# Hybrid attention trunk on 8 cores: output-gate weights streamed one granule with each head, and norm weights spread over the partitions by DMAs from SBUF to SBUF

## The chip, the cores and the metric

The kernel runs on the 8 cores of one Trainium2 chip, each on its own 32 of the 256 tokens, with no exchange between cores. Every core reads all weights itself. The time is the device time of the slowest core, in microseconds (us).

## What is computed

One decoder layer in float32, model width 2048, 256 tokens:

```python
h = rmsnorm(x, g[0]); proj = h @ w_in          # 7 parts of 1024 columns
aq, ak, av, fz, iv, qz, gz = split(proj)
attn = dilated_attention(aq, ak, av, rel_bias)  # 8 heads of 128
# HGRN2, per head: decayed scores of qz against fz, applied to iv
o = o * rsqrt(mean(o*o) + eps) * hg_gain * silu(gz)   # the output gate
x = x + rmsnorm(concat(attn, hg) @ w_out, g[1])
x = x + rmsnorm(cross_attention(rmsnorm(x, g[2]), rmsnorm(mem, g[3])) @ w_co, g[4])
x = x + rmsnorm((silu(gate) * up) @ w_down, g[6])     # on rmsnorm(x, g[5]), width 5632
```

The change touches `gz` (the output gate of the HGRN2 group), `hg_gain`, and the five norm weights g[1], g[2], g[4], g[5], g[6].

## The kernel before

**Layout.** A core's 32 tokens lie four times over the 128 partitions: partitions 32j to 32j+31 (j from 0 to 3, `TILES`) hold the same tokens and the j-th quarter of the columns. `mix` [128, 4, 128] holds the two HGRN2 head groups (first half) and the two attention groups (second half).

**The weight stream.** All weights come from HBM as granules [128, 2048] of 1 MB (the last w_gate_up part in 0.75 MB). SyncE's queue (SP) issues them in one fixed order, the list `stream` (L262 on), into a ring of 11 buffers; three granules of w_out go to spare space ahead of w_av (`SPARE_AT`, L299). Before each issue SP waits for two things: that the granule which had the buffer 11 places ago was used by TensorE (L306, counter `granule_used`), and that the granule 4 places ago has landed (L309), so that about four are on the way. The issue itself stands at L311. TensorE uses the granules in the same order and counts each one up.

**The order of the first part.** `Q_BY_HEAD` = (2, 3, 3, 3, 3, 2, 0, 0) puts so many w_q granules ahead of each head's forget-gate granule w_f. The stream is: for each of 8 heads its w_q granules and one w_f (24 granules); then per head group 4 of w_k, 2 or 3 of w_gz, 4 of w_hv; then 3 more of w_gz; then 8 of w_av, 16 of w_out, and the rest. `GATE_PARTS` = (2, 3, 3) is that division of the 8 gate granules.

**TensorE's order.** `project` (L362) multiplies a w_q granule by the tokens, 8 matmuls into bank `big[0]`; w_f is 32 matmuls (L450) into `big[1]` or `big[2]`, from which ACT takes an exponential (L805, `fz_exp`). After each of the first six w_f stands one matmul with the selector `sel` [4, 128] (L461): it spreads a part of `gain_in`, four rows of 2816 numbers with all norm weights, over the 128 partitions into bank `low`, and ACT copies it to `gains` or `hg_gain` (L809). After the w_f of head 6 the queries are turned (L340) and the relative bias is laid out (L472, L356). Then come `decay_scores`, the w_k projections of the queries (L369), turns, `sum_rows` (L391), `values` (L521) with w_hv or w_av, `score` (L378), and so on for two head groups and two kinds of heads; the whole order is written out by hand in the same function.

**The gates.** `output_gates(part)` (L475 to L486) multiplies 2, 3 and 3 granules of w_gz, 16 matmuls each, into bank `mid`. It stands after `sum_rows(0)`, before `sum_rows(1)` and before `sum_rows(2)`. Since `mid` is also used for the values, DVE takes each part out (`add_gates`, L1110 to L1116): a copy, then two additions into `gate`, which is the buffer `b_own`. TensorE waits for that (`gz_summed`) before the next values. ACT then takes the exponential of -gate (L872), and DVE makes the sigmoid, multiplies by `hg_gain` and `gate`, and the product into `mix` (L1138 to L1147). ACT writes the attention groups into the second half of `mix` (`mix_attention`, L859).

**Other users of ACT's queue.** ACT issues small loads at its start (L756 to L761) and, after the w_f of heads 1 and 2, eight DMAs from SBUF to SBUF (L816): each reads one partition of `beta` (`beta_sb` in the trace) 32 times, shifted by one number each time, and writes 32 partitions of 1 KB. These lay out the relative bias in a part of `wide_t`.

```python
                if n >= RING:
                    sp.wait_ge(granule_used, ring_order[n - RING] + 1)
                if n >= RING > on_the_way(g):
                    at, turn = (n - on_the_way(g)) % RING, (n - on_the_way(g)) // RING
                    sp.wait_ge(granule_landed[at], DMA * (turn + 1))
```

Of the kernel before, what the change touches and what calls it, by code (L numbers as in the profile page):

```python
# [27 lines left out]
P = 128  # L28
# [12 lines left out]
DH = 128  # L41
# [26 lines left out]
G_K = (HEADS + DC, HEADS + DC + 2 * BC + GATE_PARTS[0])  # L68
G_GATE = (G_K[0] + BC, G_K[1] + BC, G_K[1] + 2 * BC + GATE_PARTS[1])
G_HV = (G_GATE[0] + GATE_PARTS[0], G_GATE[1] + GATE_PARTS[1])  # L70
G_AV = G_GATE[2] + GATE_PARTS[2]
# [12 lines left out]
GAIN_W = (NB,) * 5 + (HEAD_GROUPS * DH,)  # L84
# [25 lines left out]
def trunk(nc, d, beta_dram, out):  # L110
    ctx = ExitStack()
    with ctx:
# [3 lines left out]
        def sem(name):  # L116
# [12 lines left out]
        sel = sb("sel", [TILES, P])  # L129
# [30 lines left out]
        gate = b_own  # L160
        junk = q_rows
        g_row_x = early[0:1, 0:D]
        gain_in = early[0:TILES, 2048:2048 + sum(GAIN_W)]
# [31 lines left out]
        onehot_landed, sel_landed = sem("onehot_landed"), sem("sel_landed")  # L195
# [8 lines left out]
        gain_spread, gain_copied, g_x_spread, g_mem_spread = (  # L204
            sem("gain_spread"), sem("gain_copied"), sem("g_x_spread"), sem("g_mem_spread"))
# [11 lines left out]
        gz_summed, gz_exp, gate_step = sem("gz_summed"), sem("gz_exp"), sem("gate_step")  # L217
# [45 lines left out]
        for h, count in enumerate(Q_BY_HEAD):  # L263
            stream += [d["w_q"][c] for c in range(DC)][sum(Q_BY_HEAD[:h]):sum(Q_BY_HEAD[:h]) + count] + [d["w_f"][h]]
        gates = [sum(GATE_PARTS[:n]) for n in range(len(GATE_PARTS) + 1)]
# [56 lines left out]
        def _(pe):  # L322
# [1002 lines left out]
```

## Time and profile before

| what | us |
|---|---|
| median of 3 runs | 857.17 (855.71 to 858.31) |
| the profiled execution's own time | 858.0 |
| its span, first to last instruction, slowest core (core 5) | 856.2 |
| spans of the 8 cores | 850.8 to 856.2 |
| TensorE busy | 597.7 (70%) |
| VectorE (DVE) busy | 75.1 (9%) |
| ScalarE (ACT) busy | 66.9 (8%) |
| read from HBM by the core | 285.34 MB, 334 GB/s over the span |

All views are of core 5. TensorE runs with two granted clocks, 2.4 GHz (shown as 1.00) and 1.2 GHz (0.50). "DMA share" is the mean busy share of the core's 16 DMA engines. SPq, ACTq are the DMA-issuing queues of SyncE and ScalarE; q1 is the hardware queue that SP's DMAs go through and q10 the one of ACT's. Names that the trace gives: `bank` is any PSUM bank, `early` the large buffer in which `gain_in`, `gate_f`, `logf` and others lie.

### The profile page before, as it was taken

The page shows a single profiled execution, that of the slowest core. Times are in us where ns is not written, and L with a number is a line of the kernel's source. Part 1 is how long each engine was busy: PE and PEld are TensorE (multiplying, and loading weights), DVE is VectorE, ACT ScalarE, POOL GpSimd, SP SyncE. Part 2 cuts the span into 40 slices and gives each one's busy share as a digit, 9 for nine tenths or more (in the row PEclk, how much of TensorE's full clock was granted, in tenths as well). Part 3 has the DMA queues.
Part 4 walks back from the last instruction along what each step waited for, and adds up shares of the span by engine and source line. Part 5 has one row for each costly group of instructions (what it writes and reads, how often), then busy time and mean ns, then how long its engine had stood idle before and what let it go on. Part 6 is the DMA issues. An engine that isn't in the chain of part 4 may idle for free.

```text
span 856.2 us, 8256 instructions; the slowest of 8 cores (850.8 to 856.2 us)
## 1 busy us (share of the span) xinstructions
PE 597.7 (70%) x3595; PEld 210.7 (25%) x3595; DVE 75.1 (9%) x149; ACT 66.9 (8%) x129; POOL 2.7 (0%) x14
## 2 busy tenths in 40 slices
PE   4999989997667865876655656666566666666655
PEld 1566766884011211710001000000000000000000
DVE  2200461220011100100000000000000000000000
ACT  2200331210030000100010000000000000000000
POOL 1000000000000000000000000000000000000000
PEclk9999999998566578885557555555555565555555
DMA  8999998999999999999999999999999999999996
GB/s 268 347 350 344 332 346 275 340 348 345 331 344 344 350 336 335 346 348 337 334 347 346 343 331 350 345 344 332 346 343 341 335 342 340 337 330 346 350 317 215
DMA packets 42100, 286.39 MB, mean 334 GB/s; under 512 B 4742, under 2 KB 6347, under 8 KB 10444
## 3 DMA queue, kind: packets, MB, share of 16 engines
q1 hardware_dynamic: 41378, 285.37, 97.7%
q10 hardware_dynamic: 688, 0.51, 0.2%
q8 instruction: 28, 0.46, 0.2%
q14 instruction: 6, 0.05, 0.0%
HBM read 285.34 MB, written 0.26 MB: 334 GB/s over the span
## 4 chain that ended last, share of the span: by engine, by line
DMA 75%; PE 22%; DVE 1%; issue 1%; ACT 0%; SPq 0%; ACTq 0%; DVEq 0%
DMA ring<-in_w_gu 23%; DMA ring<-in_w_down 16%; DMA ring<-in_w_gu_last 8%; PE bank L450 7%; DMA ring<-in_w_cq 6%; DMA ring<-in_w_co 6%; DMA ring<-in_w_out 6%; DMA ring<-in_w_ck 6%; PE bank L391 4%; DMA ring<-in_w_cv 3%; PE bank L378 3%; PE bank L362 2%; PE bank L340 2%; PE bank L521 1%; PE bank L369 1%; DMA consts<-in_consts 1%
## 5 line engine op out<-in xcount | busy, mean ns | idle before, releaser
L666 PE MATMUL bank<-ring,early 128*32 128x512 f32 (+1 forms) x768 | 161.8, 937 | 100.9 <-DMA ring<-in_w_gu 72.9
L362 PE MATMUL bank<-ring,early 128*32 128x512 f32 x600 | 139.3, 1025 | 78.9 <-DMA ring<-in_w_down 50.8
L666 PEld LDWEIGHTS bank<-ring,early 128*32 128x32 f32 x768 | 19.3, 137 | 240.7 <-DMA ring<-in_w_gu 167.0
L362 PEld LDWEIGHTS bank<-ring,early 128*32 128x32 f32 x600 | 15.5, 139 | 197.3 <-DMA ring<-in_w_down 113.4
L450 PE MATMUL bank<-h_t,ring 128*128 128x256 f32 x256 | 57.4, 382 | 0.0
L450 PEld LDWEIGHTS bank<-h_t,ring 128*128 128x128 f32 x256 | 48.0, 190 | 12.3 <-issue 6.1
L391 PE MATMUL bank<-att_t,rows 128*128 128x128 f32 x320 | 39.7, 288 | 0.7 <-DVE att_t L947 0.6
L391 PEld LDWEIGHTS bank<-att_t,rows 128*128 128x128 f32 x320 | 38.8, 203 | 2.2 <-issue 1.4
L369 PE MATMUL bank<-ring,early 128*32 128x512 f32 x128 | 21.6, 767 | 18.5 <-DMA ring<-in_w_ck 17.8
L362 PE MATMUL bank<-ring,mix_t 128*32 128x512 f32 x104 | 22.5, 955 | 15.7 <-DMA ring<-in_w_out 15.7
L369 PE MATMUL bank<-ring,wide_t 128*32 128x512 f32 x128 | 20.6, 769 | 9.0 <-DMA ring<-in_w_cv 9.0
L932 ACT ACTIVATE early<-bank 128x512 f32<-128x512 f32 (+1 forms) x3 | 1.7, 561 | 300.2 <-PE bank L666 300.2
L1198 DVE TENSOR_TENSOR early<-bank,early 128x512 f32<-128x512 f32 (+1 forms) x3 | 1.9, 647 | 254.8 <-ACT early L932 254.8
L378 PE MATMUL bank<-h_t,wide_t 128*128 128x256 f32 x96 | 22.6, 385 | 0.0
L981 DVE TENSOR_TENSOR early<-bank,gains 128x512 f32<-128x512 f32 x3 | 2.1, 692 | 208.5 <-ACT q_rows L742 208.5
L378 PEld LDWEIGHTS bank<-h_t,wide_t 128*128 128x128 f32 x96 | 17.6, 190 | 5.6 <-issue 3.6
L340 PE MATMUL bank<-consts,rows 128*128 128x128 f32 x64 | 13.6, 379 | 3.5 <-DVE rows L1010 3.1
L356 PE MATMUL bank<-early,ones 1*128 1x512 f32 x16 | 15.3, 1096 | 0.0
L362 PE MATMUL bank<-ring,h_t 128*32 128x512 f32 x128 | 15.0, 597 | 0.0
L742 ACT ACTIVATE q_rows<-bank 128x512 f32<-128x512 f32 (+1 forms) x5 | 2.3, 468 | 156.2 <-PE bank L362 80.1
L340 PEld LDWEIGHTS bank<-consts,rows 128*128 128x128 f32 x64 | 10.6, 196 | 9.6 <-DVE rows L1010 4.8
L340 PE MATMUL bank<-consts,wide 128*128 128x128 f32 x48 | 9.0, 334 | 3.1 <-DVE att_t L947 2.3
(145 smaller groups left out, 279.4 us busy)
## 6 DMA issues: line engine op xcount, KB each, us to landing
ring<-in_w_gu SPq DMA_DIRECT2D x64, 1024.0 KB, 12.2
ring<-in_w_down SPq DMA_DIRECT2D x43, 1024.0 KB, 12.1
ring<-in_w_gu_last SPq DMA_DIRECT2D x32, 768.0 KB, 11.7
ring<-in_w_q SPq DMA_DIRECT2D x16, 1024.0 KB, 13.3
ring<-in_w_cq SPq DMA_DIRECT2D x16, 1024.0 KB, 12.2
ring<-in_w_ck SPq DMA_DIRECT2D x16, 1024.0 KB, 12.3
ring<-in_w_cv SPq DMA_DIRECT2D x16, 1024.0 KB, 12.3
ring<-in_w_co SPq DMA_DIRECT2D x16, 1024.0 KB, 12.5
```

The lines of the kernel that those rows point to most:

```text
L340: mm = nc.tensor.transpose(turned[at][:, n * P:(n + 1) * P], source, ident)
L356: return nc.tensor.matmul(to, ones[0:1, 0:P], rhs, start=start, stop=stop)
L362: mm = nc.tensor.matmul(tile(to, j), operand, w[:, j * NB:(j + 1) * NB], start=first, stop=last)
L369: mm = nc.tensor.matmul(tile(to, j), operand[:, OWN * j:OWN * (j + 1)], w[:, j * NB:(j + 1) * NB], start=first, stop=last)
L378: mm = nc.tensor.matmul(to[:, 0:SEQ], wide_t[:, c, :], h_t[:, c, :], start=c == 0, stop=c == DC - 1)
L391: mm = nc.tensor.matmul(big[n][:, i * P:(i + 1) * P], rows[:, t, c * P:(c + 1) * P], att_t[:, g % 2, t * P:(t + 1) * P], start=t == 0, sto ...
L450: mm = nc.tensor.matmul(big[1 + h % 2][:, 0:SEQ], w[:, c * P:(c + 1) * P], h_t[:, c, :], start=c == 0, stop=c == DC - 1)
L521: mm = nc.tensor.matmul(tile(to, j, DH), rows_t(use)[:, c, OWN * j:OWN * (j + 1)], weights[:, i * NB + j * DH:i * NB + (j + 1) * DH], star ...
L666: mm = nc.tensor.matmul(tile(to[half], k, width), op_t[:, i, OWN * j:OWN * (j + 1)], w[:, k * width:(k + 1) * width], start=c == 0, stop=c ...
L742: nc.scalar.activation(scratch, source, ACT.Square, accum_out=to_col).then_inc(squared, 1)
L981: nc.vector.tensor_tensor(tmp, y, gains[:, k, :], ALU.mult).then_inc(post_scaled, 1)
L1198: nc.vector.tensor_tensor(hid[:, 0:width], big[2 * (s % 2) + 1][:, 0:width], gs[:, 0:width], ALU.mult).then_inc(hid_ready, 1)
```

## The change

The 8 gate granules move in the stream: one stands ahead of each head's w_f. TensorE sums all 128 gate matmuls into one bank, `big[3]`, and DVE copies it out once, after `factors(0)`; the gate now lies in the second half of `mix`, so that ACT waits for `mix_hg_ready` before it writes the attention groups there. The first use of `big[3]` for w_k waits for that copy. The selector and its load, the six selector matmuls and the six ACT copies go; in their place ACT issues eight DMAs that read each of the four rows of `gain_in` 32 times, 10 KB (five norm weights) and 1 KB (`hg_gain`) a time. Reads of HBM stay the same but for the 2 KB of the selector.

```diff
-G_Q = [sum(Q_BY_HEAD[:h]) + h + n for h in range(HEADS) for n in range(Q_BY_HEAD[h])]
-G_F = [h + sum(Q_BY_HEAD[:h + 1]) for h in range(HEADS)]
-GATE_PARTS = (2, 3, 3)
+G_Q = [sum(Q_BY_HEAD[:h]) + 2 * h + n for h in range(HEADS) for n in range(Q_BY_HEAD[h])]
+G_GATE = [2 * h + sum(Q_BY_HEAD[:h + 1]) for h in range(HEADS)]
+G_F = [g + 1 for g in G_GATE]
...
-        gate = b_own
+        gate = mix[:, 2:4, :].rearrange("p g d -> p (g d)")
...
-            stream += [d["w_q"][c] for c in range(DC)][sum(Q_BY_HEAD[:h]):sum(Q_BY_HEAD[:h]) + count] + [d["w_f"][h]]
+            stream += [d["w_q"][c] for c in range(sum(Q_BY_HEAD[:h]), sum(Q_BY_HEAD[:h + 1]))]
+            stream += [d["w_gz"][h], d["w_f"][h]]
         for group in range(HEAD_GROUPS):
             stream += [d["w_k"][BC * group + n] for n in range(BC)]
-            stream += [d["w_gz"][u] for u in range(gates[group], gates[group + 1])]
             stream += [d["w_hv"][BC * group + n] for n in range(BC)]
-        stream += [d["w_gz"][u] for u in range(gates[2], gates[3])]
...
-                    pe.wait_ge(*((q_rows_ready, 1), (fz_exp, HEADS), (fz_exp, HEADS), (x_gained, KT * BC))[n])
+                    pe.wait_ge(*((q_rows_ready, 1), (fz_exp, HEADS), (fz_exp, HEADS), (gate_copied, 1))[n])
...
+            def output_gate(h):
+
+                w = granule(G_GATE[h])
+                for i in range(2):
+                    c = 2 * h + i
+                    for j in range(TILES):
+                        at = (i * TILES + j) * HEAD_GROUPS * DH
+                        mm = nc.tensor.matmul(tile(big[3], j, HEAD_GROUPS * DH), h_t[:, c, PAST:SEQ],
+                                              w[:, at:at + HEAD_GROUPS * DH], start=c == 0, stop=c == DC - 1)
+                mm.then_inc(granule_used, 1)
...
                     project(big[0], h_t[:, c, PAST:SEQ], G_Q[c], c == 0, c == DC - 1)
+                output_gate(h)
                 w = granule(G_F[h])
...
-                if h < len(GAIN_W):
-
-                    if h == 0:
-                        pe.wait_ge(gain_landed, DMA)
-                        pe.wait_ge(sel_landed, DMA)
-                        pe.wait_ge(own_ready, 1)
-                    else:
-                        pe.wait_ge(gain_copied, h)
-                    nc.tensor.matmul(low[:, 0:GAIN_W[h]], sel[:, :], gain_in[:, h * NB:h * NB + GAIN_W[h]],
-                                     start=True, stop=True).then_inc(gain_spread, 1)
...
-            output_gates(0)
...
-            pe.wait_ge(gz_summed, 1)
+            pe.wait_ge(bias_ready, 1)
             values(mid, "r0", G_HV[0])
...
+            sum_rows(1)
             pe.wait_ge(mix_normed, 1)
-            output_gates(1)
-            sum_rows(1)
-            pe.wait_ge(gz_summed, 2)
             values(mid, "r1", G_HV[1])
...
-            pe.wait_ge(mix_normed, 2)
-            output_gates(2)
             sum_rows(2)
             turn_softmax(1)
-            pe.wait_ge(gz_summed, 3)
+            pe.wait_ge(mix_normed, 2)
             values(mid, "r2", G_AV)
...
+            act.wait_ge(gain_landed, DMA)
+            for j in range(TILES):
+                of, to = gain_in[j:j + 1, :], slice(OWN * j, OWN * (j + 1))
+                act.dma_start(gains[to, :, :].rearrange("p g n -> p (g n)"),
+                              bass.AP(tensor=of.tensor, offset=of.offset,
+                                      ap=[list(of.ap[0]), [0, OWN], [1, 5 * NB]])).then_inc(gains_spread, DMA)
+                act.dma_start(hg_gain[to, :],
+                              bass.AP(tensor=of.tensor, offset=of.offset + 5 * NB,
+                                      ap=[list(of.ap[0]), [0, OWN], [1, HEAD_GROUPS * DH]])).then_inc(gains_spread, DMA)
+
             act.wait_ge(g_x_spread, BC)
...
+                    act.wait_ge(gains_spread, 2 * TILES * DMA)
                     log_forget(0)
...
-            act.wait_ge(gz_summed, 3)
-            nc.scalar.activation(gate_e[:, :], gate[:, :], ACT.Exp, scale=-1.0).then_inc(gz_exp, 1)
+            act.wait_ge(gate_copied, 1)
+            nc.scalar.activation(gate_e[:, :], gate, ACT.Exp, scale=-1.0).then_inc(gz_exp, 1)
             copy_rows("r2")
             softmax_exp(1)
             copy_att(3)
+            act.wait_ge(mix_hg_ready, 1)
             mix_attention(0, mid)
...
             factors(0)
+            dve.wait_ge(granule_used, G_GATE[-1] + 1)
+            nc.vector.tensor_copy(gate, big[3][:, 0:HEAD_GROUPS * DH]).then_inc(gate_copied, 1)
             forget_sums(1)
```

## Rows read from the trace of the kernel before

**Rows 1.** The page: span, DMA strip of 40 slices, chain by engine.

```profile
span 856.2 us, 8256 instructions; the slowest of 8 cores (850.8 to 856.2 us)
...
DMA  8999998999999999999999999999999999999996
...
DMA 75%; PE 22%; DVE 1%; issue 1%; ACT 0%; SPq 0%; ACTq 0%; DVEq 0%
```

**Rows 2.** Windows of 10 us; last columns: granted clock, DMA share, GB/s.

```profile
core 5: us, PE busy (x) PEld busy (x) DVE busy (x) ACT busy (x) POOL busy (x), PEclk, DMA share, GB/s
130.00:140.00 10.00, 8.63 (x220) 7.00 (x219) 2.27 (x5) 0.00 (x0) 0.00 (x0) 1.00 0.72 243
210.00:220.00 10.00, 6.82 (x29) 1.02 (x33) 0.00 (x0) 0.28 (x1) 0.00 (x0) 0.50 1.01 353
```

**Rows 3.** Waits of SP's queue, 100 to 200 us: total us, times, longest.

```profile
SPq L311 <- PE bank L484: 7.6, 2, 7.2
```

**Rows 4.** SP issues in order (start, us, what), then all of w_gu.

```profile
38.46 5.37 SPq L311 DMA_DIRECT2D ring<-in_w_q  x3
...
96.54 9.34 SPq L311 DMA_DIRECT2D ring<-in_w_hv  x4
...
121.32 11.45 SPq L311 DMA_DIRECT2D ring<-in_w_gz  x3
...
L311 SPq DMA_DIRECT2D ring<-in_w_gu x64: 327/328/328, 433.3 to 629.0; - x64
```

**Rows 5.** Cores 5 and 7: window 125 to 150 us, then their spans.

```profile
125.00:150.00 25.00, 23.63 (x319) 17.72 (x318) 6.77 (x11) 3.56 (x9) 0.00 (x0) 1.00 0.88 287
...
125.00:150.00 25.00, 23.13 (x298) 15.27 (x296) 4.36 (x8) 2.91 (x8) 0.00 (x0) 0.93 1.00 335
...
core 5: 856.2 us, clock 0.682
...
core 7: 853.7 us, clock 0.677
```

**Rows 6.** The chain in order of time: start, us, what.

```profile
32.77 7.11 PE bank L450 x32
39.87 1.05 PE bank L461 x2
40.92 2.71 PE bank L362 x24
...
93.35 0.62 PE bank L461 x2
...
101.08 0.44 PE bank L340 x4
...
103.43 7.10 PE bank L450 x32
...
130.52 1.86 PE bank L484 x32
...
135.09 3.18 PE bank L521 x113
```

**Rows 7.** Issues of L816, DMA queues 67 to 71 us, windows around.

```profile
L816 ACTq DMA_DIRECT2D wide_t<-beta_sb x8: 509/597/616, 51.8 to 64.5; - x8
...
q1 hardware_dynamic: 171, 1.25, 88.1%
q10 hardware_dynamic: 164, 0.12, 9.0%
...
60.00:67.00 7.00, 7.00 (x42) 3.56 (x41) 0.00 (x0) 0.98 (x2) 0.00 (x0) 1.00 1.00 353
67.00:71.00 4.00, 4.00 (x20) 3.53 (x19) 0.00 (x0) 0.00 (x0) 0.00 (x0) 1.00 0.98 343
```

**Rows 8.** Timeline at 189 us: the gate's product and the attention output.

```profile
189.43 0.43 DVE L1147 TENSOR_TENSOR mix<-mix,b_own 128x256 f32<-128x256 f32 x1
...
189.85 0.37 ACT L859 ACTIVATE mix<-bank,stat 128x128 f32<-128x128 f32 x1 [3.22 <-PE bank L521]
```

More of the change, by code:

```diff
@@ L63 @@
 Q_BY_HEAD = (2, 3, 3, 3, 3, 2, 0, 0)
[L64 to L71 removed]
+G_Q = [sum(Q_BY_HEAD[:h]) + 2 * h + n for h in range(HEADS) for n in range(Q_BY_HEAD[h])]
+G_GATE = [2 * h + sum(Q_BY_HEAD[:h + 1]) for h in range(HEADS)]
+G_F = [g + 1 for g in G_GATE]
+G_K = (G_F[-1] + 1, G_F[-1] + 1 + 2 * BC)
+G_HV = (G_K[0] + BC, G_K[1] + BC)
+G_AV = G_HV[1] + BC
 G_OUT = G_AV + HEAD_GROUPS * BC
@@ L159, in trunk @@
         gate_e = qz_e
-        gate = b_own
+        gate = mix[:, 2:4, :].rearrange("p g d -> p (g d)")
         junk = q_rows
         g_row_x = early[0:1, 0:D]
-        gain_in = early[0:TILES, 2048:2048 + sum(GAIN_W)]
+        gain_in = early[0:TILES, 2048:2048 + GAIN_COLS]
         g_row_mem = early[0:1, 0:D]
@@ L473, in _ @@
                     spread(mid[:, :], key_mask[:, :], start=False).then_inc(bias_turned, 1)
-            def output_gates(part):
-                for n in range(GATE_PARTS[part]):
-                    w = granule(G_GATE[part] + n)
-                    for i in range(2):
-                        c = 2 * (sum(GATE_PARTS[:part]) + n) + i
-                        first, last = n == i == 0, (n, i) == (GATE_PARTS[part] - 1, 1)
-                        for j in range(TILES):
-                            at = (i * TILES + j) * HEAD_GROUPS * DH
-                            mm = nc.tensor.matmul(tile(mid, j, HEAD_GROUPS * DH), h_t[:, c, PAST:SEQ],
-                                                  w[:, at:at + HEAD_GROUPS * DH], start=first, stop=last)
-                    mm.then_inc(granule_used, 1)
             def turn_softmax(k):
@@ L760, in _ @@
             act.dma_start(gain_in, d["gain_rows"]).then_inc(gain_landed, DMA)
-            act.dma_start(sel[:, :], d["sel"]).then_inc(sel_landed, DMA)
             nc.scalar.preload_act_table_set("natural_log_exp_and_others")
@@ L805, in _ @@
                 nc.scalar.activation(gate_f[:, h, :], big[1 + h % 2][:, 0:SEQ], ACT.Exp, scale=-1.0).then_inc(fz_exp, 1)
-                if h < len(GAIN_W):
-                    act.wait_ge(gain_spread, h + 1)
-                    to = hg_gain[:, :] if h == GAIN_HG else gains[:, h, :]
-                    nc.scalar.activation(to, low[:, 0:GAIN_W[h]], ACT.Copy).then_inc(gain_copied, 1)
                 if h in (1, 2):
@@ L1108, in softmax_logits @@
                 nc.vector.tensor_reduce(neg_max[:, k:k + 1], att[:, k, :], AX.X, ALU.max, negate=True).then_inc(max_ready, 1)
-            def add_gates(part):
-                dve.wait_ge(granule_used, G_GATE[part] + GATE_PARTS[part])
-                if part == 0:
-                    nc.vector.tensor_copy(gate[:, :], mid[:, 0:HEAD_GROUPS * DH]).then_inc(gz_summed, 1)
-                else:
-                    dve.wait_ge(gz_summed, part)
-                    nc.vector.tensor_tensor(gate[:, :], gate[:, :], mid[:, 0:HEAD_GROUPS * DH], ALU.add).then_inc(gz_summed, 1)
             def invert_sum(k):
@@ L1140, in _ @@
             nc.vector.reciprocal(gate_e[:, :], gate_e[:, :]).then_inc(gate_step, 1)
-            dve.wait_ge(gain_copied, len(GAIN_W))
-            nc.vector.tensor_tensor(gate[:, :], gate[:, :], hg_gain[:, :], ALU.mult).then_inc(gate_step, 1)
+            dve.wait_ge(gains_spread, 2 * TILES * DMA)
+            nc.vector.tensor_tensor(gate, gate, hg_gain[:, :], ALU.mult).then_inc(gate_step, 1)
             dve.wait_ge(gate_step, 3)
-            nc.vector.tensor_tensor(gate[:, :], gate[:, :], gate_e[:, :], ALU.mult).then_inc(gate_step, 1)
+            nc.vector.tensor_tensor(gate, gate, gate_e[:, :], ALU.mult).then_inc(gate_step, 1)
             dve.wait_ge(gate_step, 4)
@@ L1147, in _ @@
             nc.vector.tensor_tensor(mix[:, 0:HEAD_GROUPS, :], mix[:, 0:HEAD_GROUPS, :],
-                                    gate[:, :].rearrange("p (g d) -> p g d", g=HEAD_GROUPS), ALU.mult).then_inc(mix_hg_ready, 1)
+                                    gate.rearrange("p (g d) -> p g d", g=HEAD_GROUPS), ALU.mult).then_inc(mix_hg_ready, 1)
             invert_sum(1)
```

17 lines of the change are left out of this document (5 added, 12 removed).

## Prediction

> **What bounds the kernel now.** I read the page's span, DMA strip and chain first [rows 1]. The chain that ended last is DMA for 75% and TensorE for 22%, and the strip shows the 16 DMA engines at nine tenths or more in nearly every slice. So the kernel is one weight stream: its time is what the stream must carry, plus the time in which the DMA engines have nothing to do. TensorE's part of the chain lies before 190 us, but an engine that is busy there costs something only if it leaves the DMA engines idle. I looked for that next, in windows of 10 us: between 130 and 140 us the DMA share is 0.72, so 2.8 us are lost [rows 2]. The wait list of SyncE's queue says who did it: SP stood before the ring for a buffer that an output-gate matmul (L484) had to release, 7.2 us in one wait [rows 3]. In the order of SP's issues it is among the three gate granules whose first is issued at 121.32 us [rows 4]: granule 39 needs the buffer of granule 28, the first gate granule, which TensorE reaches only at 130.52 us [rows 6].
>
> The other cores tell what that hole is worth. From 125 to 150 us core 5 has a DMA share of 0.88 (3.0 us lost), core 7 has 1.00; their spans are 856.2 and 853.7 us, 2.5 us apart [rows 5]. I take 2.0 us for filling it in the slowest core, since other cores with little of the hole stand near 854 us.
>
> **Pace of the stream.** Past the ring of 11, granule n is issued when granule n-4 has landed. Granule 11 goes out at 38.46 us and granule 30 (first w_hv) at 96.54 us: 3.06 us each; w_gu later needs 195.7/63 = 3.11 us [rows 4]. So granule n lands at 96.5 + 3.06 x (n - 26) while nothing holds SP.
>
> **Gates with the heads.** The same 8 granules and 128 matmuls, in another place. Before, 24 granules were used by 110.5 us; now 32 are. In the old order a head took 7.1 us for w_f, 1.05 us for the gain matmul and 2.7 us for three w_q granules [rows 6]: 10.9 us for 4 granules, below the stream's 12.2 us, but TensorE began with a full ring. Now a middle head is 7.1 + 2.7 + 0.93 (one gate granule, half of 1.86 us) = 10.7 us against 5 x 3.06 = 15.3 us of stream. TensorE will catch up with the stream at about the third head and wait for it: its relief is not time saved. The last heads: w_f granules 27, 29 and 31 land at 99.6, 105.7 and 111.8 us, each 4.2 us later with the spreads (below). So head 5 ends at 103.8 + 7.1 = 110.9; gate 0.93 and w_f 7.1 give 118.9; the turn of the queries and the bias 2.35 us (101.08 to 103.43 us before) gives 121.3; gate and w_f of head 7 give 129.3 us, 18.8 us later than before, with 1.9 + 2.7 + 2.7 us of gates taken out of what follows.
>
> Does the hole come back? It does where SP needs a buffer that TensorE is late with. The first candidate is granule 36 (first w_hv), whose buffer takes granule 47. Before, TensorE used its first w_hv granule at about 135.9 us, 25.4 us after the heads [rows 6]; without the 1.9 us of gates it is 23.5 us: 129.3 + 23.5 = 152.8 us. SP wants to issue granule 47 when granule 43 lands: 96.5 + 17 x 3.06 + 4.2 = 152.8 us. It is on time to within the error of this sum, and before, 7.2 us of lateness cost only 2.8 us, as up to four granules are still in flight. So the new hole is 0, with about 1 us above it. For w_av (granule 48 and on) the three spare granules give 9 us more room.
>
> **Spreads by DMA.** Removed: six matmuls with their weight loads (5 x 1.05 + 0.62 us) and six ACT copies. TensorE waits for the stream anyway, so they are worth nothing in time. Added: eight issues on ACT, four of 32 x 10 KB and four of 32 x 1 KB, 1.44 MB in all. Their issue costs ACT about 0.6 us each (L816 [rows 7]), 4.8 us from about 32 us on, while it would wait for the first w_f until about 40 us: hidden; without that cover it would delay the first exponential. The eight pass no wait of SP's queue; ACT's wait for gain_landed comes long after that load. The consumers, log_forget(0) at about 110 us and the later norms, leave some 70 us.
> What they cost is DMA time, and nothing covers that. The nearest rows are the eight bias spreads of 32 KB (L816), from SBUF to SBUF, 32 readings of one partition. Between 67 and 71 us they moved 0.12 MB with 9.0% of the engines' time, 0.36 us, and the total rate was 343 GB/s, against 353 GB/s in the stretch before [rows 7]. So a byte from SBUF costs what a byte of the stream costs: 1.44/0.12 x 0.36 = 4.3 us, and by the stream's pace 1.375 MiB x 3.06 = 4.2 us. I take 4.2 us. Below, it may be 2 us if these packets use time in which the engines wait for HBM. Above, the same row gives 0.12 MB in 4 us, 30 GB/s, if that is the most that one source partition yields: 48 us (third rival).
>
> **Small edits.** The gate copy on DVE (about 0.4 us, once instead of three times) stands before forget_sums(1), which waits for the last w_f anyway, 7 us later. w_k's fourth bank waits for that copy: hidden by the same 7 us. ACT now waits for mix_hg_ready before mix_attention(0), because the gate lies in mix: before, that product began at 189.43 us and took 0.43 us, and mix_attention(0) started at 189.85 us [rows 8], so 0 to 0.1 us, and the 7.8 us of sum_rows(3) cover it. What queues behind on ACT is copy_rows("r3"), 2 us later.
>
> **Sum.** The profiled execution took 858.0 us (span 856.2), 0.8 us over the median of 857.17. 858.0 + 4.2 - 2.0 = 860.2 us there, 859.4 us as a median; with a little for a new hole **859.5 us**. A measurement of this kernel can tell about 0.3% (2.6 us) from no change, so this lies at that edge.
>
> **Rivals.**
> - *TensorE late.* Waiting for weights, TensorE loses its clock: between 210 and 220 us it was at 0.50 (1.2 GHz) and 29 matmuls took 6.82 us, 235 ns each, against 2.71/24 = 113 ns at full clock [rows 2, 6]. The heads with waits look like that stretch, apart from their 7.1 us bursts. If the w_f of head 5 runs wholly at 1.2 GHz, the heads end 7.1 us later, as much as the old lateness of 7.2 us, and a hole of 2.8 us is back: 859.4 + 2.6 = 862 us. Against it: w_f is dense work, and the last two follow without a wait.
> - *Cheap spreads.* At the lower bound of 2 us and less, and the hole gone with its full 2.5 us: 855.5 to 857 us. For it: the cores without the hole end at 853.7 us. Against it: the total rate did not rise beside the bias spreads. This is the side on which the change is not slower.
> - *The source partition as a bound.* All eight DMAs read partitions 0 to 3, and 32 copies of 10 KB ask much more at once than 1 KB packets did. In the row, 171 packets of the stream went beside 164 of the spreads, about one for one [rows 7]. If the DMA engines stand while one partition yields 30 GB/s, the 1.44 MB take 48 us. The 16 engines have 24 such packets each (8 of 10 KB, 8 of 1 KB, 8 completions), beside which some 24 x 16 packets of the stream go, under 3 MB or 9 us of its work. Net 39 us in place of 4.2: 859.4 - 4.2 + 39 = 894 us. It decides if ten-kilobyte readings of one partition are served one after another. Against it: the bias spreads ran at the rate their turns gave and slowed nothing.
> The Trainium skill speaks for this last one: its page SBUF — State Buffer (Door 1: the DMA port swizzle) says that DMA bandwidth goes with the number of ports that the partitions reach, and measured 27.6 GB/s for partitions 0 to 3. An estimate by that figure is 52 us for the spreads. No run here shows it for readings of this size.
>
> **Chances.** The forecast's case 0.56 (its own range 857.5 to 861.5 us; 0.32 within 0.3%, 0.24 slower), TensorE late 0.12 (slower 0.10, within 0.02), cheap spreads 0.16 (faster 0.06, within 0.10), source partition 0.16 (slower). So faster 0.06, same 0.44, slower 0.50. The range of 855.5 to 864 us leaves out the last case and some 0.02 below.
>
> **What would show it.** Right: no SP wait on L484; DMA share near 1.00 from 130 to 140 us; L450 and L362 waiting for in_w_f and in_w_q from the third head on; the last w_f ending near 129 us; the spreads landed within about 15 us of their issue, w_q issues in that stretch 4 us late in all, and everything behind shifted by that. TensorE late: PEclk at 0.50 in a w_f after 95 us and SP waiting on L521. Cheap spreads: the w_gu issues no later than before. Source partition: DMA packets between 35 and 85 us that last microseconds, at a low GB/s. The prediction is wrong if the stream's pace outside of that stretch changes, or if the spreads take over 6 us of it.

## The result, and the profile after

The changed kernel takes **896.7 us** (median of 10 runs, 895.7 to 904.5) against 857.0 us before (10 runs): ratio 1.048, 95% interval 1.045 to 1.051. The forecast was 859.5 us with a range to 864 us; the third rival, the source partition as a bound, had said 894 us. In some executions the cores of one die run at a lower granted clock and end several us later; "undisturbed" below means without that.

The page of the changed kernel (its slowest core, 7; slices of 22.4 us) answers to [rows 1]:

```profile
span 897.1 us, 8226 instructions; the slowest of 8 cores (889.3 to 897.1 us)
...
DMA  8998999999799999999999999999999999999996
GB/s 275 231 117 179 346 343 344 334 337 342 279 310 342 341 346 335 340 344 348 332 343 342 346 337 334 344 341 337 338 343 345 339 339 329 340 331 329 348 330 237
...
q1 hardware_dynamic: 41378, 285.37, 93.1%
q10 hardware_dynamic: 1064, 1.96, 4.7%
```

The two lower strips have to be read together. The DMA engines are nearly as busy as before, eight to nine tenths in the second to fourth slice, but there they move 231, 117 and 179 GB/s in place of some 340. Busy is not moving. The two queue rows say whose packets hold them: q1 is SP's stream of weights, q10 is ACT's queue. Its 1.96 MB are 0.7% of the bytes and take 4.7% of the engines' time, 42 us of 897.

Core 0 is a cleaner one to look at (core 7 has a second loss between 190 and 270 us, in which its granted clock was 0.81; more on it in the last section; cores 0 to 3 do not have it, and end at 889 to 892 us). Its windows answer to [rows 2]; the last columns are granted clock, DMA share and GB/s (a packet's whole time counts in the window in which it starts, so with long packets a share can pass 1.00):

```profile
30.00:40.00 10.00, 10.00 (x68) 6.93 (x64) 0.00 (x0) 0.00 (x0) 0.00 (x0) 1.00 1.25 175
40.00:50.00 10.00, 2.85 (x32) 0.85 (x24) 0.00 (x0) 0.00 (x0) 0.00 (x0) 0.70 0.96 94
50.00:60.00 10.00, 0.91 (x9) 0.28 (x2) 0.00 (x0) 0.00 (x0) 0.00 (x0) 0.50 0.93 147
60.00:70.00 10.00, 9.21 (x32) 7.39 (x32) 0.00 (x0) 0.51 (x2) 0.00 (x0) 0.78 0.89 69
70.00:80.00 10.00, 1.94 (x8) 0.23 (x8) 0.00 (x0) 0.15 (x1) 0.00 (x0) 0.56 1.28 140
...
90.00:100.00 10.00, 8.60 (x37) 5.45 (x34) 0.00 (x0) 0.00 (x0) 0.00 (x0) 0.57 0.99 361
130.00:140.00 10.00, 8.93 (x61) 6.10 (x60) 0.00 (x0) 0.38 (x1) 0.00 (x0) 1.00 1.01 349
```

From 30 to 80 us all traffic together averages 125 GB/s; at 90 us the stream is back at its pace. Between 130 and 140 us, where 0.72 stood before, the DMA share is 1.01: the old hole is gone. The queues from 47 to 82 us (core 7), and the issues to landing:

```profile
DMA packets 626, 3.88 MB, mean 111 GB/s; under 512 B 116, under 2 KB 183, under 8 KB 183
...
q10 hardware_dynamic: 222, 0.97, 82.1%
q1 hardware_dynamic: 404, 2.91, 19.7%
...
gains<-early ACTq DMA_DIRECT2D x2, 320.0 KB, 30.3
```

q10 moved 0.97 MB in 35 us, which is 27.7 GB/s, and held 82.1% of the 16 engines to do so; the stream got the rest. A spread of 320 KB took 30.3 us from issue to landing, where the prediction had about 15. ACT's timeline on core 0 shows what the full queue did to the issuing engine:

```profile
29.05 0.59 ACTq L781 DMA_DIRECT2D gains<-early  x1
...
35.65 14.52 ACTq L781 DMA_DIRECT2D gains<-early  x1
...
64.12 5.27 ACTq L784 DMA_DIRECT2D hg_gain<-early  x1
69.49 0.38 ACT L791 ACTIVATE early<-bank 128x256 f32<-128x256 f32 x1 [39.58 <-PE bank L456]
```

An issue that takes 0.59 us when the queue has room takes up to 14.52 us when it has none, and the first exponential starts at 69.49 us. The stream behind it is late once and for all, and otherwise unchanged (w_gu issues on core 0, to be held against the last of [rows 4]):

```profile
L305 SPq DMA_DIRECT2D ring<-in_w_gu x64: 327/328/328, 470.9 to 665.1; - x64
```

The first is 37.6 us late, and the 64 take 194.2 us against 195.7.

### The profile page after: what moved, and what is told of

It is laid out like the page before. It is cut to its first block, busy times and chain, and to the rows that moved or that the text cites. A ratio compares the mean times of both kernels' runs of the same rounds, so it can differ in the third digit from the quotient of the medians.

```text
span 897.1 us, 8226 instructions; the slowest of 8 cores (889.3 to 897.1 us)
## 1 busy us (share of the span) xinstructions
PE 619.1 (69%) x3583; PEld 225.7 (25%) x3583; DVE 74.3 (8%) x147; ACT 63.4 (7%) x123; POOL 2.8 (0%) x14
## 3 DMA queue, kind: packets, MB, share of 16 engines
q10 hardware_dynamic: 1064, 1.96, 4.7%
## 4 chain that ended last, share of the span: by engine, by line
DMA 85%; PE 13%; DVE 1%; SPq 1%; issue 1%; ACT 0%; DVEq 0%
DMA ring<-in_w_gu 22%; DMA ring<-in_w_down 15%; DMA ring<-in_w_gu_last 8%; DMA ring<-in_w_q 7%; DMA ring<-in_w_cq 6%; DMA ring<-in_w_ck 6%; DMA ring<-in_w_cv 6%; DMA ring<-in_w_co 6%; DMA ring<-in_w_gz 4%; PE bank L385 4%; DMA ring<-in_w_f 3%; DMA ring<-in_w_out 2%; PE bank L456 2%; PE bank L372 2%; PE bank L504 2%
## 5 line engine op out<-in xcount | busy, mean ns | idle before, releaser
L643 PE MATMUL bank<-ring,early 128*32 128x512 f32 (+1 forms) x768 | 166.6, 964 | 95.7 <-DMA ring<-in_w_gu 69.2
L456 PE MATMUL bank<-h_t,ring 128*128 128x256 f32 x256 | 63.9, 413 | 18.7 <-DMA ring<-in_w_f 18.7
L456 PEld LDWEIGHTS bank<-h_t,ring 128*128 128x128 f32 x256 | 52.7, 209 | 31.2 <-DMA ring<-in_w_f 21.9
L385 PE MATMUL bank<-att_t,rows 128*128 128x128 f32 x320 | 43.4, 306 | 1.1 <-DVE att_t L931 0.6
L385 PEld LDWEIGHTS bank<-att_t,rows 128*128 128x128 f32 x320 | 42.8, 221 | 1.9 <-DVE att_t L931 0.8
L356 PE MATMUL bank<-ring,h_t 128*32 128x512 f32 x128 | 18.0, 683 | 14.8 <-DMA ring<-in_w_q 14.8
L372 PE MATMUL bank<-h_t,wide_t 128*128 128x256 f32 x96 | 26.5, 433 | 0.0
L372 PEld LDWEIGHTS bank<-h_t,wide_t 128*128 128x128 f32 x96 | 20.2, 219 | 7.3 <-issue 4.3
L356 PE MATMUL bank<-ring,mix_t 128*32 128x512 f32 x104 | 16.7, 783 | 4.3 <-DMA ring<-in_w_out 4.3
L440 PE MATMUL bank<-ring,h_t 128*32 128x256 f32 x128 | 10.3, 446 | 6.6 <-DMA ring<-in_w_gz 6.6
```

What stands on the lines that cost most here:

```text
L356: mm = nc.tensor.matmul(tile(to, j), operand, w[:, j * NB:(j + 1) * NB], start=first, stop=last)
L372: mm = nc.tensor.matmul(to[:, 0:SEQ], wide_t[:, c, :], h_t[:, c, :], start=c == 0, stop=c == DC - 1)
L385: mm = nc.tensor.matmul(big[n][:, i * P:(i + 1) * P], rows[:, t, c * P:(c + 1) * P], att_t[:, g % 2, t * P:(t + 1) * P], start=t == 0, sto ...
L440: mm = nc.tensor.matmul(tile(big[3], j, HEAD_GROUPS * DH), h_t[:, c, PAST:SEQ], w[:, at:at + HEAD_GROUPS * DH], start=c == 0, stop=c == DC ...
L456: mm = nc.tensor.matmul(big[1 + h % 2][:, 0:SEQ], w[:, c * P:(c + 1) * P], h_t[:, c, :], start=c == 0, stop=c == DC - 1)
L643: mm = nc.tensor.matmul(tile(to[half], k, width), op_t[:, i, OWN * j:OWN * (j + 1)], w[:, k * width:(k + 1) * width], start=c == 0, stop=c ...
```

## The experiments

**The two halves apart.** First the gates alone, with the norm weights spread by TensorE and ACT as before (diffs are against the changed kernel):

```diff
-                act.dma_start(gains[to, :, :].rearrange("p g n -> p (g n)"),
-                              bass.AP(tensor=of.tensor, offset=of.offset,
-                                      ap=[list(of.ap[0]), [0, OWN], [1, 5 * NB]])).then_inc(gains_spread, DMA)
...
+                    nc.tensor.matmul(low[:, 0:GAIN_W[h]], sel[:, :], gain_in[:, h * NB:h * NB + GAIN_W[h]],
+                                     start=True, stop=True).then_inc(gain_spread, 1)
```

> The changed kernel with the norm weights spread by the selector matmuls and ACT copies again, as before; the gate granules stay with the heads. My theory (the loss is all in the spreads by DMA; one source partition gives about 28 GB/s and the DMA engines stand while they wait for it): DMA share near 1.00 from 130 to 150 us, the hole gone, 855 us (853.5 to 857). Rival (moving the gates makes TensorE late and shares in the loss): 860 us or more, with SP waiting for TensorE between 130 and 210 us.

It took 858.35 us against 858.86 us, ratio 0.998 (0.995 to 1.001), where I had expected 855 (each run is held against the kernel before on its own chip, which is why the figure for before changes). Core 5, the slowest of the profiled execution: waits of SP's queue, the window, and the w_f of the third and of the last head on TensorE:

```profile
SPq L307 <- PE bank L515: 3.3, 3, 2.6
```

```profile
130.00:140.00 10.00, 7.65 (x55) 5.03 (x48) 7.39 (x17) 3.65 (x6) 0.00 (x0) 0.83 1.00 339
```

```profile
54.20 7.17 PE L458 MATMUL bank<-h_t,ring 128*128 128x256 f32 x32 [0.90 <-DMA ring<-in_w_f]
...
119.92 7.17 PE L458 MATMUL bank<-h_t,ring 128*128 128x256 f32 x32
```

SP's wait on the gate matmuls is gone. A shorter one on the values (L515) stands later, up to 2.6 us between 150 and 165 us, but the DMA share stays at 1.00 there, so no stall of the stream took the old one's place. TensorE waits for w_f from the third head on and ends the last one at 127.1 us. The medians differ by 0.5 us, and undisturbed dies average 854.9 us with the change and 855.0 without: a gain is not shown, though the interval would still allow one of some 4 us.

Then the spreads alone, with the gates in their old three places:

```diff
-            stream += [d["w_gz"][h], d["w_f"][h]]
+            stream += [d["w_q"][c] for c in range(DC)][sum(Q_BY_HEAD[:h]):sum(Q_BY_HEAD[:h]) + count] + [d["w_f"][h]]
...
+            stream += [d["w_gz"][u] for u in range(gates[group], gates[group + 1])]
```

> The kernel before with only the spreads done by the eight DMAs; the gates stay in three parts. My theory: 35 to 42 us slower than before, 892 to 899 us; the stream's stand also fills the old hole, so that little more than the changed kernel's 40 us is to be seen. Rival (the loss comes from the two edits together, the stream being short of granules because of the new order): clearly less than 35 us.

896.36 us, ratio 1.042 (1.033 to 1.050): 37.5 us slower. The whole loss is in the spreads. SP's old wait on a gate matmul is back in it:

```profile
SPq L309 <- PE bank L472: 5.6, 2, 5.2
```

**The size of the pieces.** In the first try each DMA was written as ten pieces of 1 KB:

```diff
-                act.dma_start(gains[to, :, :].rearrange("p g n -> p (g n)"),
+                act.dma_start(gains[to, :, :].rearrange("p g (a n) -> p (g a) n", n=256),
...
-                                      ap=[list(of.ap[0]), [0, OWN], [1, 5 * NB]])).then_inc(gains_spread, DMA)
+                                      ap=[list(of.ap[0]), [0, OWN], [256, 10], [1, 256]])).then_inc(gains_spread, DMA)
```

> The changed kernel with each 10 KB reading cut into ten of 1 KB, the same bytes from the same four partitions. My theory (a DMA engine stands only as long as the packet that it is at waits for its data, so small packets let the stream through between them): the spreads still take some 45 us, at 25 to 35 GB/s, but the stream runs beside them at over 250 GB/s; 860 to 868 us. Rival A (every byte from one partition costs the engines its waiting, whatever the packet's size): 890 us or more. Rival B (the long packet itself is slow, not the source): the spreads rise well over 35 GB/s and are through in under 20 us, 858 to 861 us.

895.75 us (1.034 to 1.048), and it says nothing of size: the queue row has the same count of packets as the changed kernel, so the pieces, which are neighbours on both sides, had been joined again. (That 895.75 us meets rival A's 890 or more is therefore no evidence for it.)

```profile
q10 hardware_dynamic: 1064, 1.96, 4.8%
```

With one DMA for each piece, 8 (1 KB) or 4 (2 KB) of them ahead of the first head and as many with each of the next:

```diff
+            pieces = [(j, at, min(256, 5 * NB + HEAD_GROUPS * DH - at)) for j in range(TILES) for at in range(0, 5 * NB, 256)]
...
+            spread_pieces(8)
...
+                if h < 5:
+                    spread_pieces(8)
```

> The changed kernel with the spreads as 44 DMAs of 32 x 1 KB, like the bias spreads: eight ahead of the heads and eight after each of the first heads' exponentials. Same bytes, same four source partitions. (The kernel with pieces inside one DMA moved packets of 10 KB all the same, so it did not test this.) My theory (one source partition gives 28 to 30 GB/s, and an engine stands only for the packet that it is at): beside packets of 1 KB the stream gets its 10 bytes for each of theirs, which is no more than the source can feed; the 1.44 MB cost 4 to 6 us, 862 to 865 us. Rival (bytes from one partition cost their time at 30 GB/s whatever the packets): 890 us or more.

> As the kernel with pieces of 1 KB, but the norm weights in 20 DMAs of 32 x 2 KB. My theory: the turns now ask some 56 GB/s of the source, which gives 29: the spreads take 1.31/29 = 45 us and the stream carries 7 MB beside them, 20 us of its work, so 25 us are lost: 876 to 888 us, between the two others. Rival A (small packets free altogether): 865 us or less. Rival B (the size plays no part): 890 us or more.

Pieces of 1 KB: 858.7 and 858.8 us in its two undisturbed runs, beside 857.5 us before, 1.3 us more, and below the 862 us that I had expected. Its other eight runs were disturbed, so that the median of all ten is 865.8 us (ratio 1.009, 1.006 to 1.012); none of the 13 runs of the kernel before was, and why is open. Cores 0 and 1, undisturbed in all ten, average 855.6 us against 853.6, 2.0 us more. So I put the cost at 1.3 to 2 us. Pieces of 2 KB: 870.8 us, ratio 1.016 (1.014 to 1.018), 13 us more, between my theory's 876 us and rival A's 865.

Was it the size, or that ScalarE offered them slowly? The same 44 DMAs of 1 KB packets, all issued ahead of the first head:

```diff
-            spread_pieces(8)
+            spread_pieces(44)
...
-                if h < 5:
-                    spread_pieces(8)
```

> The changed kernel with the gains read in 40 DMAs of 32 packets of 1 KB and the head group's gains in 4 more, as in the run with pieces of 1 KB, but all 44 are issued ahead of the first head, not 8 with each of the first heads. ScalarE then issues 32 KB per 0.62 us, 52 GB/s, against the 27.7 GB/s that the transfers from one partition got behind the kernel's end. If it was the size of the packet that made the pieces of 1 KB nearly free, the stream keeps over 320 GB/s from 30 to 70 us, and the run comes to 858 to 862 us (ScalarE's first exponential some 27 us later costs nothing that the stream waits for). If it was that they were issued slowly, the engines stand again: the stream falls to some 150 to 200 GB/s while the pieces are under way, 1 KB packets take 300 to 500 ns in place of 46, and the run comes to 875 to 892 us.

873.25 us against 860.0 us, ratio 1.015 (1.013 to 1.016): 13 us, between the two cases, and neither alone is right. The rows of q10 (packets, MB, share of the 16 engines) for 1 KB with each head (core 0, 30 to 70 us), 2 KB (core 1, 30 to 70 us) and 1 KB at once (core 2, 50 to 90 us):

```profile
q10 hardware_dynamic: 1445, 1.00, 11.6%
```

```profile
q10 hardware_dynamic: 768, 0.92, 36.6%
```

```profile
q10 hardware_dynamic: 1491, 1.02, 37.7%
```

This is the most telling comparison of the study. In 40 us each got 0.92 to 1.02 MB, 23 to 26 GB/s, and the changed kernel 27.7: the source gives much the same to all. What differs is how many engines stand at it meanwhile: 12%, 37%, 38% and 82%. The losses go in the same order: 1.3 to 2, 13, 13 and 38 us. How long the offer lasts matters too. The first two rows are 1 KB with each head from 30 to 60 and from 60 to 80 us, the others 1 KB at once from 30 to 40 and from 45 to 50 us:

```profile
q10 hardware_dynamic: 1051, 0.72, 8.5%
q10 hardware_dynamic: 819, 0.56, 24.2%
...
q10 hardware_dynamic: 316, 0.22, 7.0%
q10 hardware_dynamic: 197, 0.13, 31.1%
```

With each head ScalarE offers 8 x 32 KB in the 10.6 us between its first two exponentials, 25 GB/s, just what the source can give, and few engines stand; they do stand from 60 us on, when the bias spreads have joined. Offered all at once, faster than that, few stand in the first 10 us and a third of them soon after, at bytes per us that have hardly grown. From 45 to 50 us 197 packets of the stream went beside those 197, one for one: an engine between two packets of the stream stands for one small packet or for one large one.

**Other sources.** The same eight DMAs reading HBM, and then reading each destination's own 32 partitions of the input rows:

```diff
-                of, to = gain_in[j:j + 1, :], slice(OWN * j, OWN * (j + 1))
+                of, to = d["gain_rows"][j:j + 1, :], slice(OWN * j, OWN * (j + 1))
```

```diff
+                act.dma_start(gains[to, :, :].rearrange("p g n -> p (g n)"), flat[to, 0:5 * NB]).then_inc(gains_spread, DMA)
+                act.dma_start(hg_gain[to, :], flat[to, 0:HEAD_GROUPS * DH]).then_inc(gains_spread, DMA)
```

> The changed kernel with the same eight DMAs reading the four rows in HBM instead of SBUF, 32 times each, in packets of 10 KB and 1 KB, at the same moment. My theory (the source partition of SBUF is what is slow): the spreads cost their bytes alone, 4 us, 858 to 861 us. Rival (writing 32 partitions at a time, or a source row read 32 times over from anywhere, is what is slow): 880 us or more.

> The changed kernel with the same eight DMAs in shape and destination, each reading 32 partitions of the token rows once instead of one partition 32 times (so the norm weights are wrong numbers). My theory (the single source partition is what is slow): the packets take 0.4 to 0.6 us, the spreads cost their bytes, 861 to 864 us. Rival (copies from SBUF to SBUF, or into 32 partitions at a time, are slow from any source): 880 us or more. What is over 863 us would lie with the destination, as 866 us from HBM may do.

From HBM: 866.4 us, ratio 1.008 (1.005 to 1.011), between my theory's 861 and the rival's 880. From 32 partitions (the norm weights then hold other numbers): 869.95 us, where cores 0 to 5 end at 860 to 862 us and cores 6 and 7, at a lower clock, at 866 and 867 us; on undisturbed dies the two are 7.6 and 7.2 us above the kernel before. With one and the same amount and size of packet, 30 of the 38 us are gone as soon as the source is not one partition. What is left lies in two windows (from HBM, core 7, then from 32 partitions, core 0):

```profile
30.00:40.00 10.00, 10.00 (x72) 7.05 (x68) 0.00 (x0) 0.47 (x2) 0.00 (x0) 1.00 1.00 287
40.00:50.00 10.00, 5.26 (x38) 2.65 (x31) 0.00 (x0) 0.00 (x0) 0.00 (x0) 0.76 1.01 255
```

```profile
30.00:40.00 10.00, 10.00 (x68) 6.93 (x64) 0.00 (x0) 0.38 (x1) 0.00 (x0) 1.00 1.02 277
40.00:50.00 10.00, 3.93 (x33) 2.25 (x26) 0.00 (x0) 0.00 (x0) 0.00 (x0) 0.83 1.00 246
```

The same dip from either source, so it belongs to what they share: 10 KB packets, or a destination of 32 partitions at a time. One DMA from 128 partitions to 128 tells these apart:

```diff
+            act.dma_start(gains[:, :, :].rearrange("p g n -> p (g n)"), flat[:, 0:5 * NB]).then_inc(gains_spread, DMA)
+            act.dma_start(hg_gain[:, :], flat[:, 0:HEAD_GROUPS * DH]).then_inc(gains_spread, DMA)
```

> The changed kernel, but the gains and the head group's gains are read by one DMA of 128 packets of 10 KB and one of 128 packets of 1 KB, each partition from its own partition of the input rows, so that the norm weights hold wrong numbers: what is left out is that they come from the one partition. The bytes are the same 1.44 MB. The versions that wrote 32 partitions at a time, from HBM or from 32 partitions, lost some 8 us with packets of 10 KB, while packets of 1 KB lost about 1. If the 32 partitions of the destination cost that, this one comes to 858 to 862 us. If packets of 10 KB in the way of the stream cost it, it stays at 864 to 870 us.

861.2 us in all four runs, its cores at 854 to 860 us. (The kernel before took 868 us on that chip by its cores 6 and 7; its cores 0 to 5 had 850 to 858 us.) So it is not the 10 KB packets. What is left is the destination of 32 partitions, or the split into four DMAs, which went with it and was not tested apart. Pieces of 1 KB, also written to 32 partitions at a time, cost only 1.3 to 2 us, so that destination alone is not enough: large packets, or a faster offer, belong to it. Core 0:

```profile
30.00:40.00 10.00, 10.00 (x68) 6.93 (x64) 0.00 (x0) 0.99 (x3) 0.00 (x0) 1.00 1.00 381
40.00:50.00 10.00, 10.00 (x72) 7.04 (x64) 0.00 (x0) 0.14 (x1) 0.00 (x0) 1.00 1.01 358
```

Here 1.44 MB more cost some 2 us, not the 4.2 us of their bytes, since the same engines at the same share move 381 GB/s.

**What the limit belongs to.** A first probe set groups of four DMAs with four packets each beside the stream, one group for each choice of source partitions:

```diff
+                for i in range(4):
+                    act.dma_start(early[base + i:base + i + 16:4, 5888:8448], sources).then_inc(probed, DMA)
```

> The kernel with the gates moved and the selector matmuls kept, plus three times four DMAs of 4 x 10 KB from the token rows into unused space, on four DMA engines each: first one source partition read four times (about 33 us), then partitions 0 to 3 (after the first exponential, about 41 us), then partitions 0, 4, 8 and 12 (about 52 us). If one partition is the bound: 10 KB packets of 1.3 to 1.5 us in the first, 0.4 to 0.6 us in the second and third. If a group of neighbouring partitions shares one port, as the Trainium skill's page SBUF — State Buffer (Door 1) has it: 1.3 to 1.5 us in the first and the second, 0.4 to 0.6 us in the third. If neither, 0.4 to 0.6 us in all.

858.3 us, and no group stood out, which is the expectation's third case. It decides nothing: the four DMAs from one partition moved 0.16 MB from 33 to 41 us, 20 GB/s at 0.43 us a packet. Four engines that also serve the stream asked for less than one partition gives. The second put the probes behind the last store, each waiting for the one ahead:

```diff
+            probe(0, [(to(i), again(0, 4)) for i in range(4)])
+            probe(1, [(to(i), flat[0:4, 0:2560]) for i in range(4)])
+            probe(2, [(to(i), flat[0:16:4, 0:2560]) for i in range(4)])
+            probe(3, [(slice(64 + 4 * i, 68 + 4 * i), flat[0:16:4, 0:2560]) for i in range(4)])
+            probe(4, [(slice(0, 32), again(0, 32)), (slice(32, 64), again(1, 32))])
+            probe(5, [(slice(0, 32), flat[0:32, 0:2560]), (slice(32, 64), flat[32:64, 0:2560])])
+            probe(6, [(slice(0, 32), flat[0:128:4, 0:2560]), (slice(32, 64), flat[1:128:4, 0:2560])])
+            probe(7, [(slice(0, 128), flat[:, 0:2560])])
```

> The kernel with the gate granules moved and the norm weights still spread by TensorE, plus eight transfers from SBUF to SBUF one after another behind the last store of the output, when the stream of weights is over; their results are used by nothing, and they lengthen the run, so the total is not compared. All move packets of 10 KB. In order: (0) 4 DMAs of 4 packets, all read from partition 0; (1) the same from partitions 0 to 3; (2) the same from partitions 0, 4, 8 and 12; (3) as (2), into neighbouring partitions; (4) 2 DMAs of 32 packets, all read from partition 0, and from partition 1; (5) 2 DMAs of 32 packets from partitions 0 to 31 and 32 to 63; (6) 2 DMAs of 32 packets from partitions 0, 4 to 124 and 1, 5 to 125; (7) one DMA of 128 packets from 128 partitions to 128. If one source partition gives about 30 GB/s whatever asks, (4) takes 64 packets of 10 KB = 0.66 MB over that, 20 to 24 us, and (5) to (7) at 10 KB per 0.65 us on each of 16 engines 2.6 to 5 us plus about 2 us of start. If what is slow is not the partition but a transfer inside SBUF of 10 KB packets as such, all of (4) to (7) take about 5 us per packet and engine, 20 us for (4) to (6) and 40 us for (7). If the limit belonged to a group of neighbouring source partitions and not to the one partition, (1) would be as slow as (0), and (2) faster.

Windows of core 5, one for each probe in order:

```profile
854.50:861.30 6.80, 0.00 (x0) 0.00 (x0) 0.00 (x0) 0.00 (x0) 0.00 (x0) 0.50 0.21 24
862.00:869.50 7.50, 0.00 (x0) 0.00 (x0) 0.00 (x0) 0.00 (x0) 0.00 (x0) 0.50 0.21 22
870.00:873.50 3.50, 0.00 (x0) 0.00 (x0) 0.00 (x0) 0.00 (x0) 0.00 (x0) 0.50 0.11 47
874.00:878.00 4.00, 0.00 (x0) 0.00 (x0) 0.00 (x0) 0.00 (x0) 0.00 (x0) 0.50 0.17 41
879.00:903.00 24.00, 0.00 (x0) 0.00 (x0) 0.00 (x0) 0.00 (x0) 0.00 (x0) 0.50 0.95 28
904.50:909.00 4.50, 0.00 (x0) 0.00 (x0) 0.00 (x0) 0.00 (x0) 0.00 (x0) 0.50 0.73 146
910.00:915.00 5.00, 0.00 (x0) 0.00 (x0) 0.00 (x0) 0.00 (x0) 0.00 (x0) 0.50 0.88 131
917.00:922.50 5.50, 0.00 (x0) 0.00 (x0) 0.00 (x0) 0.00 (x0) 0.00 (x0) 0.50 0.80 238
```

DMA share x 16 x window / packets gives the time of a packet. 16 packets from partition 0 took 0.21 x 16 x 6.8 / 16 = 1.43 us each, and from partitions 0 to 3 1.58 us, the same; from partitions 0, 4, 8 and 12 0.39 us. The fourth probe read the same four partitions but wrote neighbouring ones, and took 0.68 us: the destination counts as well. So the limit on reading is on a group of neighbouring partitions, not on the one. With 32 packets to a DMA all 16 engines stand: 0.95 x 16 x 24 / 64 = 5.7 us for a packet, 28 GB/s in all. 128 to 128 partitions take 0.55 us a packet, a tenth of that. The Trainium skill's page SBUF — State Buffer (Door 1: the DMA port swizzle) says that partitions 0 to 3 share one of 16 ports, measured at 27.6 GB/s, that a step of 4 partitions changes the port, and that 32 neighbouring partitions reach 8 of the 16. By the first two rules the trace agrees, at 28 GB/s; the third would explain the dip that only 128 partitions do away with.

Last, the same test beside the stream: the rows in partitions 0, 4, 8 and 12, or in 0 to 3, read by 32 DMAs of four packets:

```diff
+        gain_in = early[0:4 * TILES:4, 2048:2048 + GAIN_COLS]
...
+                    act.dma_start(gains[OWN * j + i:OWN * (j + 1):8, :, :].rearrange("p g n -> p (g n)"),
+                                  bass.AP(tensor=of.tensor, offset=of.offset,
+                                          ap=[list(of.ap[0]), [0, 4], [1, 5 * NB]])).then_inc(gains_spread, DMA)
```

> The changed kernel, but the four rows of the norm weights lie in partitions 0, 4, 8 and 12, and the gains are read in 32 DMAs of four packets of 10 KB, one after another from the four rows, each into four partitions that are 8 apart (the head group's gains as before, 32 packets of 1 KB from each row). Nothing of the computation changes. Behind the kernel's end 4 engines at a time took 1.5 us for a packet of 10 KB from one partition or from partitions 0 to 3, and 0.39 us from partitions 0, 4, 8 and 12. If four neighbouring partitions share one way out of about 27.7 GB/s, these have four: a packet takes 0.4 to 1.5 us, the 128 of them 3 to 12 us of 16 engines, and the run comes to 860 to 870 us. If the limit is on each partition alone or on 10 KB packets as such, it is what its neighbour with the rows in partitions 0 to 3 gives.

> The same 32 DMAs of four packets of 10 KB, in the same order, with the rows in partitions 0 to 3 as the change has them. If the four share one way out of 27.7 GB/s, 1.31 MB takes 47 us of it, packets take up to 5.9 us once all 16 engines ask, and the run comes to 885 to 897 us, near the changed kernel's 896. If each partition had its own, it comes to the time of the run with the rows in partitions 0, 4, 8 and 12, within 2 us.

Apart 874.3 us against 860.0 (ratio 1.018, 1.014 to 1.021), together 871.5 and 873.1 us in its two undisturbed runs (1.014, 1.012 to 1.016; the other two took 885 us). Both expectations of my theory were wrong: apart is not quicker in the end, and together is far from 896 us. By their totals alone the rival, each partition with a limit of its own, would have it. The issues of the gains show the groups all the same, apart first, then together (duration min/median/max in ns, first and last start):

```profile
L782 ACTq DMA_DIRECT2D gains<-early x32: 579/579/622, 29.2 to 48.5; - x32
```

```profile
L782 ACTq DMA_DIRECT2D gains<-early x32: 579/1545/3209, 30.5 to 77.0; - x32
```

From one group the queue fills, and ScalarE is held until 77 us; from four it never is. And from 50 to 65 us q10 moved 47 GB/s apart (core 1) and 25 GB/s together (core 7):

```profile
q10 hardware_dynamic: 384, 0.70, 18.6%
```

```profile
q10 hardware_dynamic: 71, 0.37, 6.9%
```

So the groups are there; the total hangs on something else. The engines hardly stand at the source (q10 from 35 to 75 us, apart and together), and some are idle: the DMA share is 0.80 and 0.71 in windows of the run with the rows apart.

```profile
q10 hardware_dynamic: 567, 1.49, 13.0%
```

```profile
q10 hardware_dynamic: 202, 1.04, 8.0%
```

```profile
60.00:70.00 10.00, 2.23 (x12) 0.23 (x8) 0.00 (x0) 0.00 (x0) 0.00 (x0) 0.63 0.80 236
70.00:80.00 10.00, 6.77 (x28) 4.51 (x29) 0.00 (x0) 0.00 (x0) 0.00 (x0) 0.52 0.71 236
```

A loss with idle engines looks like work that is laid on a few of them: a granule lands when its last part does, 16.8 us after its issue for w_q in that stretch, against 13.3 us for w_q in the kernel before. The Trainium skill's page DMA: Bandwidth & Descriptors (Why a DMA increments its semaphore by 16 and not by 1) says that a DMA whose outer dimension is 4 uses the four lowest-numbered engines. By it each of four engines would carry 32 packets of 10 KB; at about 0.4 us each an estimate is 13 us, which is the loss. The trace does not name the engine of a packet, but in its packet records at most four of the 10 KB packets of ACT's queue are under way at once, apart as well as together, at a median of 0.47 and 0.44 us; in the changed kernel it is 16 of them at 5 us. So there are four at a time; that their load makes the loss stays argued.

## Why the prediction was wrong

- **The price of the spreads** is the step that failed. I took 4.2 us, the cost of bytes in the stream; they cost 38 us. The prediction had read 30 GB/s for one source partition out of [rows 7] and worked out 39 us net from it. It took the other end because the bias spreads "ran at the rate their turns gave and slowed nothing". That shows no cost of a short offer, and not that there is no limit: they moved 0.12 MB in 4 us, 30 GB/s, about what the source gives, and were over before engines came to stand. The 44 DMAs of 1 KB at once also held only 7.0% of the engines in their first 10 us, and 31.1% from 45 to 50 us. 1.44 MB asked for at once is another case.
- **The third rival** had the mechanism, engines that stand while the source yields 30 GB/s, where 27.7 was measured; its sign, packets of microseconds at a low GB/s, is there. It spoke of one partition, and the limit is that of the group of partitions 0 to 3, in which all four rows lie. That its 894 us is only 2.7 us short is in part luck: the spreads took some 52 us, not 48, but 5.55 MB of the stream went beside them (core 0, 30 to 85 us), not under 3 MB.
- **The bytes** were mis-sized as well, the other way: from 128 partitions, or at 25 GB/s in 1 KB packets, the 1.44 MB cost some 2 us, as the lower bound had it.
- **The hole** went, as said, and no other came while the clock was undisturbed; it was worth 0 to 1 us by the medians, not 2.0. The 2.5 us between the spans of cores 5 and 7 [rows 5], from which the term came, were no measure of it.
- **TensorE with the gates** was right: it waits for w_f from the third head on, and with the gates alone ends at 127.1 us, against 129.3 - 4.2 = 125.1 us (the gain matmuls, still there, are some of the rest). In the changed kernel it ends at 164 us, as late as the stream.
- **ScalarE's issues** were costed at 4.8 us beside an idle wait; they took 40 us, as the queue was full. I see no cost of its own in that here: on core 0 SP waited for TensorE 1.6 us in all, over the whole run. It is not free in general: with the rows together (core 7) the first exponential starts at 86.7 us, and SP then stands 4.2 us for a buffer of w_f.
- **The wait for mix_hg_ready** now ends last before the first attention group, as said: on core 0 TensorE's last matmul for it ends at 234.56 us, DVE's product at 234.62 us, and ACT starts at 234.68 us, 0.1 us late.

## What to carry to other kernels

Before a broadcast inside SBUF (one source row copied to many partitions) goes by DMA, divide its bytes by what the source's group of partitions gives, 28 GB/s here, and ask how many engines will stand in that time: it is their share, not the bytes, that the other queues pay. Offer it no faster than it gives, in small packets, or leave the spreading to TensorE: no version here that spread by DMA was faster than the kernel before on undisturbed dies. Spreading the source over groups raised its rate, but in the shape tried here saved nothing. Where a row of the old profile shows a rate, ask whether it was a limit or only what was asked for; if it can't be told, the range must hold both. And a slice with busy DMA engines and a low GB/s is a stall, however full it looks.

## What the runs showed that I had not expected

- A DMA issue took ScalarE up to 14.5 us when its queue was full.
- The engines moved 381 GB/s at a share of 1.00 with a transfer inside SBUF beside the stream, against some 345 with the stream alone.
- Reading partitions 0, 4 to 124 was no faster than reading 0 to 31 (1.1 and 0.8 us a packet in the windows above), though four partitions at a step of 4 were. Both wrote partitions 0 to 63, and the fourth probe shows that the destination counts; why one is slower than the other is open.
- When TensorE's granted clock falls, it is late for the stream. On core 7 of the changed kernel, at 0.81 from 180 to 270 us, SP stood 22.3 us before buffers of the values (L504), and the DMA share fell to 0.67 from 240 to 250 us; on core 0, at 1.00, it stood 0.3 us there and the share was 0.99. Whether the gates' move adds to this is not shown; dies at a lower clock also ended some 10 us later in the kernel before:

```profile
SPq L305 <- PE bank L504: 22.3, 10, 8.5
```
